# Hybrid decoder step on one core: the expert retrieval's Gelus in groups of four in place of one by one

## The chip, the cores and the metric

The kernel runs on one core of a Trainium2 chip: TensorE (matmuls), VectorE, ScalarE (activation functions), GpSimd and the sync engine SP, with 16 DMA engines between the chip's main memory and the core's SBUF. The metric is the device time of one execution in microseconds; for several executions, the median.

## The reference

The reference is one inference step of a two-layer decoder: layer 0 mixes tokens with a gated delta rule, layer 1 with latent attention, and each layer ends with a PEER block, an expert retrieval. 512 prompt tokens and 8 sample tokens share all weights. The change lies in the PEER block, which is run once per layer:

```python
def peer_ffn(xn, w_q, sub_keys, u_tab, v_tab):        # cut
    q = (x2 @ w_q).reshape(T, PEER_HEADS, 2, PEER_HALF)
    s = jnp.einsum('thpd,hpnd->thpn', q, sub_keys, preferred_element_type=jnp.float32)
    sv, si = lax.top_k(s, PEER_TOPK)
    cand = (sv[:, :, 0, :, None] + sv[:, :, 1, None, :]).reshape(...)
    top_s, top_i = lax.top_k(cand, PEER_TOPK)
    idx = ...                                         # 16 of 16384 experts per token and head
    gate = jax.nn.softmax(top_s, axis=-1)
    def block(args):
        xb, ib, gb = args
        h = jnp.einsum('td,ted->te', xb, u_tab[ib], preferred_element_type=jnp.float32)
        act = jax.nn.gelu(h, approximate=False) * gb
        return jnp.einsum('te,ted->td', act.astype(xb.dtype), v_tab[ib])
```

PEER_HEADS is 8, PEER_TOPK is 16, the model width is 1024, all in float32. So for each token and head 16 rows of `u_tab` and `v_tab` are fetched, one dot product is made with each row of `u`, and the rows of `v` are summed with the weights gelu(dot) x gate.

## The kernel before

The function `peer` walks over 8 heads. One pass over a head has four units, t = 0 to 3, one for each block of 128 prompt tokens (one token per partition). A unit has 16 slots, c = 0 to 15, one for each retrieved expert. The passes 1 to 6 are a hardware loop, the first and the last are written out.

For one slot:

- GpSimd issues an indirect gather (L1011) of one row of `uv` per token, 8 KB (u and v side by side), so 1 MB, into one of 8 ring buffers (`RING = 8`, buffer c mod 8). It waits until TensorE is done with the slot 8 before (`pv`).
- VectorE multiplies the u half by the normed token and sums it to one number per token (L1141, `dot`), into column c of `hs`.
- ScalarE makes Gelu of that column into `hg` (L1059), then the matrix `diag` for this slot (L1063): the gate matrix `gated`, an identity times the gate, scaled by `hg`. It waits for `dot` of this slot.
- TensorE multiplies `diag` by the v half, 2 x 512 columns (L1275), and adds to `po` over the 16 slots. Each multiplication leaves two records in the trace, so a slot has four. Then it signals `pv`.

Between the slots stands other work, in an order written out by hand. On VectorE: behind slot 3 and slot 7 the two halves of the top-k for the next unit (`retrieve`; the first half waits for the scores `pS`), behind slot 11 the sum of the unit before into `x` (L1133) and the next gate matrix `gated` (L1087), behind slot 13 the two halves of the top-k of the 8 sample tokens (first half in unit 0, second in unit 1) and their gates in unit 2. On ScalarE: behind slot 8 (`WEIGH_C = 8`) the exp for the next unit's softmax (L1033, `weigh`), for which the activation table is changed and changed back; in unit 2, behind slots 1 and 13, the copies of the next head's two query halves from PSUM (`queries`, L1028 and L1029), of which the first waits for the score matmuls that TensorE issues at the start of unit 2. On TensorE: at each unit's start the scores for the next unit (L1211), and between the slots the projection of the next head's queries (L1196, L1197), two steps behind slots 3, 7, 11 and 15 of unit 1, one step behind each of the slots 3 to 10 of unit 2. SP loads the 1 MB of query weights of the next head in two halves.

Of the kernel before, what the change touches and what calls it, by code (L numbers as in the profile page):

```python
# [24 lines left out]
ACT = mybir.ActivationFunctionType  # L25
# [9 lines left out]
NT = SEQ // P  # L35
# [14 lines left out]
TOPK = 16  # L50
# [12 lines left out]
def after(eng, *waits):  # L63

    for sem, value in waits:
        if not isinstance(value, int) or value > 0:
            eng.wait_ge(sem, value)
# [41 lines left out]
class Marks:  # L109
# [11 lines left out]
    def at(self, name, i, k):  # L121
        return self.sems[name], i * self.per[name] + k
# [701 lines left out]
WEIGH_C = 8  # L824
# [88 lines left out]
def peer(core, layer, oT, os, w_out):  # L913
# [5 lines left out]
    HALF = D // 2  # L919
    UNITS = NT * H  # L920
    T = NT + 1
    weight, keys, uv = (core.i[f"{n}{layer}"] for n in ("w_peer", "keys", "uv"))
    with Marks(core, "peer", o_w0=16, o_w1=16, gain=16, o_made=2, o_added=2, square=1, mean=1, root=1, inverse=1, row=1, turned=2, copied=1, copied2=1,
               inp=48, w0=16, w1=16, q_first=2, first_out=2, q_made=2, q_out=4, scored=1, top=TOP_STEPS, exped=1, gate=2, spread=1,
               dot=TOPK, gelu=TOPK, diag=TOPK, pv=TOPK, added=1, sscored=1, stop=TOP_STEPS, sexped=1, sgate=2, flip=1,
# [56 lines left out]
        with nc.Block() as block:  # L982
# [39 lines left out]
            def _(act):  # L1022
# [31 lines left out]
                def head(h, first, last):  # L1054
                    for t in range(NT):
                        u, a = NT * h + t, t % 2
                        for c in range(TOPK):
                            after(act, at("dot", u, c + 1))
                            act.activation(hg[a][:, c:c + 1], hs[a][:, c:c + 1], ACT.Gelu).then_inc(s["gelu"], 1)  # L1059
                            after(act, at("gelu", u, c + 1), at("spread", u, 1))  # L1060
                            if c >= RING or t or not first:
                                after(act, at("pv", u, c - RING + 1))
                            act.activation(diag[:, c % RING, :], gated[a][:, c, :], ACT.Copy, scale=hg[a][:, c:c + 1]).then_inc(s["diag"], 1)  # L1063
                            if c == WEIGH_C and not (last and t == NT - 1):
                                weigh(u + 1)
                            if c == WEIGH_C and t == 2:
                                after(act, at("stop", h, TOP_LOW), at("sgate", h, 0))
                                act.activation(ks.e[:, :], ks.tv[:, :], ACT.Exp, bias=ks.low[:, 0:1], accum_out=ks.z[:, 0:1]).then_inc(s["sexped"], 1)
                            if c == 1 and t == 2 and not last:
                                queries(h + 1, 0)  # L1070
                            if c == 13 and t == 2 and not last:
                                queries(h + 1, 1)
# [1140 lines left out]
```

## Time and profile before

| | us |
|---|---|
| runs shown: median of 3 | 4148.74 (4140.13 to 4150.84) |
| profiled execution | 4140.13 |
| its span in the trace | 4138.4 |

| engine | busy us | share of the span |
|---|---|---|
| TensorE matmuls | 3518.4 | 85% |
| VectorE | 2718.4 | 66% |
| GpSimd | 1443.3 | 35% |
| ScalarE | 1189.2 | 29% |

The software DMA queue, which carries the gathers, moved 1133.58 MB of the 1207.99 MB. The retrieval of layer 0 lies between about 700 and 2100 us, that of layer 1 between about 2750 and 4100 us; in them the DMA engines move 400 to 420 GB/s. How to read the rows further down: a timeline row gives an instruction's start and length in microseconds, its engine, line and tiles, how many instructions are merged in it, and in brackets how long the engine had been idle and what ended that. A row of the costliest groups gives busy time, mean nanoseconds of one instruction, then the idle time in front of them and its releaser. The length of a GpSimd DMA row is that of the issue, not of the transfer; a landing shows where VectorE's dot product waited for it.

### The profile page before, as it was taken

The page shows a single profiled execution, that of the slowest core. Times are in us where ns is not written, and L with a number is a line of the kernel's source. Part 1 is how long each engine was busy: PE and PEld are TensorE (multiplying, and loading weights), DVE is VectorE, ACT ScalarE, POOL GpSimd, SP SyncE. Part 2 cuts the span into 40 slices and gives each one's busy share as a digit, 9 for nine tenths or more (in the row PEclk, how much of TensorE's full clock was granted, in tenths as well). Part 3 has the DMA queues.
Part 4 walks back from the last instruction along what each step waited for, and adds up shares of the span by engine and source line. Part 5 has one row for each costly group of instructions (what it writes and reads, how often), then busy time and mean ns, then how long its engine had stood idle before and what let it go on. Part 6 is the DMA issues. An engine that isn't in the chain of part 4 may idle for free. (4 is left out here: it accounts for less than half of the span.)

```text
span 4138.4 us, 46412 instructions
## 1 busy us (share of the span) xinstructions
PE 3518.4 (85%) x13207; PEld 1885.3 (46%) x13207; DVE 2718.4 (66%) x6452; ACT 1189.2 (29%) x3153; POOL 1443.3 (35%) x1196
## 2 busy tenths in 40 slices
PE   7997888889788897888878789898888888888887
PEld 6877884434333343333333467543333343333332
DVE  3665443777778777787724434348778778787885
ACT  2451211233232333233312322113232333232331
POOL 0014320444444444445400011015444444445452
PEclk8998889999999999999879889899999999999998
DMA  2220003899999999999921025439999999999998
GB/s 94 72 79 13 12 12 119 343 419 403 407 406 405 404 414 400 418 395 414 416 108 59 11 116 209 159 117 413 416 409 403 409 409 406 408 406 405 410 417 339
DMA packets 195498, 1207.99 MB, mean 292 GB/s; under 512 B 28744, under 2 KB 40272, under 8 KB 58720
## 3 DMA queue, kind: packets, MB, share of 16 engines
q0 software_dynamic: 153600, 1133.58, 67.0%
q1 hardware_dynamic: 41696, 72.24, 5.2%
q8 instruction: 63, 1.03, 0.1%
q14 instruction: 139, 1.14, 0.1%
HBM read 1197.88 MB, written 7.86 MB: 291 GB/s over the span
## 5 line engine op out<-in xcount | busy, mean ns | idle before, releaser
L1275 PE MATMUL po<-ring,diag 128*128 128x512 f32 x4096 | 2006.0, 638 | 397.8 <-ACT diag L1063 394.3
L1011 POOL DMA_INDIRECT ring<-in_uv,idx x1024 | 1262.3, 1233 | 1656.4 <-PE po L1275 1258.5
L1141 DVE SCALAR_TENSOR_TENSOR ring<-ring,xn 128x1024 f32<-128x1024 f32 x1024 | 1218.2, 1223 | 432.7 <-DMA ring<-in_uv,idx 369.1
L1275 PEld LDWEIGHTS po<-ring,diag 128*128 128x128 f32 x4096 | 784.4, 201 | 1443.8 <-issue 779.4
L1059 ACT ACTIVATE hg<-hs 128x1 f32<-128x1 f32 x1024 | 205.4, 201 | 1710.6 <-DVE ring L1141 1704.0
L1063 ACT ACTIVATE diag<-gated,hg 128x128 f32<-128x128 f32 x1024 | 411.2, 402 | 64.1 <-ACT hg L1059 6.9
L1196 PE MATMUL wide<-xnT,w 128*128 128x512 f32 (+1 forms) x512 | 263.7, 601 | 2.1 <-ACT q L1029 1.5
L292 PE MATMUL acc<-xnT,w 128*128 128x260 f32 x1024 | 230.6, 386 | 0.7 <-ACT inp L413 0.7
L292 PEld LDWEIGHTS acc<-xnT,w 128*128 128x128 f32 x1024 | 196.4, 192 | 38.4 <-issue 7.4
L1197 PEld LDWEIGHTS wide<-xnT,w 128*128 128x128 f32 x512 | 98.5, 192 | 117.2 <-issue 110.1
L1087 DVE TENSOR_TENSOR gated<-const,gate 128x2048 f32<-128x2048 f32 x64 | 146.9, 2296 | 2.2
L1224 PE MATMUL po<-ring,oT 128*128 128x512 f32 x256 | 114.0, 606 | 20.4 <-DMA ring<-in_w_gdn_out 11.1
L1196 PEld LDWEIGHTS wide<-xnT,w 128*128 128x128 f32 x512 | 91.9, 194 | 82.8 <-issue 82.8
L555 POOL TENSOR_TENSOR gU<-const,cols 128x512 f32<-128x512 f32 x8 | 8.4, 1046 | 333.5 <-POOLq L130 293.8
L1607 POOL COPY knh<-kn 128x512 f32 x8 | 4.9, 615 | 317.9 <-POOLq L130 227.8
L764 DVE TENSOR_TENSOR U<-pB,U 128x256 f32<-128x256 f32 x48 | 20.4, 425 | 121.8 <-PE pB L620 121.8
L2034 DVE COPY cT<-b 128x512 f32<-128x512 f32 x64 | 44.2, 690 | 71.2 <-PE b L1856 70.6
L1224 PEld LDWEIGHTS po<-ring,oT 128*128 128x128 f32 x256 | 49.4, 195 | 80.8 <-issue 60.1
L1141 DVE DVE_READ_ACCUMULATOR ring<-ring,xn 128x1 f32 x1024 | 83.2, 81 | 0.0
L1059 ACT ACT_TABLE_LOAD x64 | 82.1, 1283 | 1.1
L1033 ACT ACT_TABLE_LOAD x64 | 82.1, 1283 | 1.1
L1133 DVE TENSOR_TENSOR x<-po,x 128x1024 f32<-128x1024 f32 x64 | 78.1, 1220 | 2.6 <-PE po L1275 2.6
(466 smaller groups left out, 3914.4 us busy)
## 6 DMA issues: line engine op xcount, KB each, us to landing
w<-in_w_gdn SPq DMA_DIRECT2D x32, 512.0 KB, 3.5
w<-in_w_peer SPq DMA_DIRECT2D x32, 512.0 KB
ring<-in_uv,idx POOLq DMA_INDIRECT x1024
out_ssm_s<-states SPq DMA_DIRECT2D x4, 1024.0 KB
ring<-in_w_gdn_out SPq DMA_DIRECT2D x4, 1024.0 KB, 10.7
ring<-in_w_mla_out SPq DMA_DIRECT2D x4, 1024.0 KB, 11.0
wq<-in_w_uq SPq DMA_DIRECT2D x1, 3072.0 KB, 14.9
x<-in_x_prompt SPq DMA_DIRECT2D x1, 2048.0 KB
```

Of the source, the lines that this page charges most:

```text
L292: last = pe.matmul(acc[c % 2][:, r, :], w[:, c, k, :], xnT[:, k, PART * r:PART * r + PART], start=k == 0, stop=k == KD - 1)
L1011: pool.indirect_dma_start(out=ring[:, c % RING, :], out_offset=None, in_=uv, in_offset=bass.IndirectOffsetOnAxis(ap=idx[t % 2][:, c:c + 1] ...
L1033: act.activation(k.e[:, :], k.tv[:, :], ACT.Exp, bias=k.low[:, 0:1], accum_out=k.z[:, 0:1]).then_inc(s["exped"], 1)
L1059: act.activation(hg[a][:, c:c + 1], hs[a][:, c:c + 1], ACT.Gelu).then_inc(s["gelu"], 1)
L1063: act.activation(diag[:, c % RING, :], gated[a][:, c, :], ACT.Copy, scale=hg[a][:, c:c + 1]).then_inc(s["diag"], 1)
L1087: dve.tensor_tensor(gated[b][:, :, :], core.const[:, C_ID:C_ID + 1, :].to_broadcast([P, TOPK, P]), gate[:, :].rearrange("p (c o) -> p c o" ...
L1133: dve.tensor_tensor(core.x[:, t, :], po[t % 2][:, :], core.x[:, t, :], ALU.add).then_inc(s["added"], 1)
L1141: dve.scalar_tensor_tensor(ring[:, c % RING, 0:D], ring[:, c % RING, 0:D], 1.0, xn[:, t, :], ALU.mult, ALU.mult, accum_out=hs[a][:, c:c + ...
L1196: pe.matmul(pq[:, start:], w[:, p, j, :], xnT[:, j, start:SEQ], start=j == 0, stop=j == KD - 1)
L1197: last = pe.matmul(pqs[:, :], w[:, p, j, :], xnT[:, j, SEQ:ROWS], start=j == 0, stop=j == KD - 1)
L1224: last = pe.matmul(po[t % 2][:n, HALF * e:HALF * e + HALF], rows, wo[:, k, HALF * e:HALF * e + HALF], start=k == 0, stop=k == KD - 1)
L1275: last = pe.matmul(po[a][:, HALF * e:HALF * e + HALF], diag[:, c % RING, :], ring[:, c % RING, D + HALF * e:D + HALF * e + HALF], start=c ...
```

## The change

A group is now four slots (`GRP_C = 4`). ScalarE waits for the fourth dot product of a group, makes one Gelu over four columns, and then the four diagonals. The exp for the next unit stands behind the second group (`WEIGH_G = 1`), that is behind slot 7 in place of slot 8. The first copy of the next head's queries stands at the start of unit 2, ahead of its first group, the second at its end. The waits for free `diag` buffers are two per unit, and the semaphore `gelu` counts four per unit in place of 16. The programs of TensorE, VectorE, GpSimd and SP are the same.

```diff
--- before.py
+++ after.py
@@ -821,7 +821,8 @@
 
 
 
-WEIGH_C = 8
+GRP_C = 4
+WEIGH_G = 1
 TOP_STEPS = 27
 TOP_HALF = 10
 TOP_LOW = 18
@@ -917,12 +918,13 @@
 
     nc = core.nc
     HALF = D // 2
+    GRPS = TOPK // GRP_C
     UNITS = NT * H
     T = NT + 1
     weight, keys, uv = (core.i[f"{n}{layer}"] for n in ("w_peer", "keys", "uv"))
     with Marks(core, "peer", o_w0=16, o_w1=16, gain=16, o_made=2, o_added=2, square=1, mean=1, root=1, inverse=1, row=1, turned=2, copied=1, copied2=1,
                inp=48, w0=16, w1=16, q_first=2, first_out=2, q_made=2, q_out=4, scored=1, top=TOP_STEPS, exped=1, gate=2, spread=1,
-               dot=TOPK, gelu=TOPK, diag=TOPK, pv=TOPK, added=1, sscored=1, stop=TOP_STEPS, sexped=1, sgate=2, flip=1,
+               dot=TOPK, gelu=GRPS, diag=TOPK, pv=TOPK, added=1, sscored=1, stop=TOP_STEPS, sexped=1, sgate=2, flip=1,
                flipped=2, rowed=1, sdot=1, sgelu=1, szero=1, sact=2, spv=1, smoved=2, sadded=1,
                **{f"landed{r}": 32 for r in range(RING)}) as s, ExitStack() as ctx:
         at = s.at
@@ -1054,22 +1056,23 @@
                 def head(h, first, last):
                     for t in range(NT):
                         u, a = NT * h + t, t % 2
-                        for c in range(TOPK):
-                            after(act, at("dot", u, c + 1))
-                            act.activation(hg[a][:, c:c + 1], hs[a][:, c:c + 1], ACT.Gelu).then_inc(s["gelu"], 1)
-                            after(act, at("gelu", u, c + 1), at("spread", u, 1))
-                            if c >= RING or t or not first:
-                                after(act, at("pv", u, c - RING + 1))
-                            act.activation(diag[:, c % RING, :], gated[a][:, c, :], ACT.Copy, scale=hg[a][:, c:c + 1]).then_inc(s["diag"], 1)
-                            if c == WEIGH_C and not (last and t == NT - 1):
+                        if t == 2 and not last:
+                            queries(h + 1, 0)
+                        for g in range(GRPS):
+                            after(act, at("dot", u, GRP_C * (g + 1)))
+                            act.activation(hg[a][:, GRP_C * g:GRP_C * g + GRP_C], hs[a][:, GRP_C * g:GRP_C * g + GRP_C], ACT.Gelu).then_inc(s["gelu"], 1)
+                            after(act, at("gelu", u, g + 1), at("spread", u, 1))
+                            for c in range(GRP_C * g, GRP_C * g + GRP_C):
+                                if c == RING or c == 0:
+                                    after(act, at("pv", u, c - RING + GRP_C) if c or t or not first else (s["pv"], 0))
+                                act.activation(diag[:, c % RING, :], gated[a][:, c, :], ACT.Copy, scale=hg[a][:, c:c + 1]).then_inc(s["diag"], 1)
+                            if g == WEIGH_G and not (last and t == NT - 1):
                                 weigh(u + 1)
-                            if c == WEIGH_C and t == 2:
+                            if g == WEIGH_G and t == 2:
                                 after(act, at("stop", h, TOP_LOW), at("sgate", h, 0))
                                 act.activation(ks.e[:, :], ks.tv[:, :], ACT.Exp, bias=ks.low[:, 0:1], accum_out=ks.z[:, 0:1]).then_inc(s["sexped"], 1)
-                            if c == 1 and t == 2 and not last:
-                                queries(h + 1, 0)
-                            if c == 13 and t == 2 and not last:
-                                queries(h + 1, 1)
+                        if t == 2 and not last:
+                            queries(h + 1, 1)
 
                 turns(act, head)
                 act.wait_ge(s["sdot"], NS)
```

ScalarE around the start of unit 2 in the loop over heads, before (`hs`, `hg`, `gated` have two buffers, by unit parity: _323, _325, _321 are unit 1's, _322, _324, _320 unit 2's; `q` is the queries' tile, `wide` their PSUM; REGISTER_ALU rows compute a semaphore's target):

```order
L1059 ACTIVATE hg_325<-hs_323 128x1
L1063 ACTIVATE diag_326<-gated_321,hg_325 128x128
L67 ISA
L1059 ACTIVATE hg_324<-hs_322 128x1
L67 REGISTER_ALU x2
L1063 ACTIVATE diag_326<-gated_320,hg_324 128x128
L67 REGISTER_ALU
L1059 ACTIVATE hg_324<-hs_322 128x1
L67 REGISTER_ALU
L1063 ACTIVATE diag_326<-gated_320,hg_324 128x128
L67 ISA
L67 REGISTER_ALU
L1028 ACTIVATE q_293<-wide_351 128x512
L1029 ACTIVATE q_293<-wide_351 128x8
```

The same place now (four diagonals merged in a row, x4):

```order
L1063 ACTIVATE hg_325<-hs_323 128x4
L67 REGISTER_ALU
L1068 ACTIVATE diag_326<-gated_321,hg_325 128x128 x4
L67 ISA
L67 REGISTER_ALU
L1030 ACTIVATE q_293<-wide_351 128x512
L1031 ACTIVATE q_293<-wide_351 128x8
L67 ISA
L1063 ACTIVATE hg_324<-hs_322 128x4
L67 ISA
L67 REGISTER_ALU x2
L1068 ACTIVATE diag_326<-gated_320,hg_324 128x128 x4
```

Before, the Gelus and diagonals of unit 2's slots 0 and 1 stood ahead of the copies; now the copies stand ahead of all of unit 2's, right behind the last group of unit 1.

The second place, ScalarE around the exp in unit 1 of the loop, before (`e`, `z` are the exp's outputs, `tv`, `low` come from VectorE's top-k behind slot 7; the rows are slots 7, 8, exp, 9):

```order
L67 REGISTER_ALU
L1059 ACTIVATE hg_325<-hs_323 128x1
L1063 ACTIVATE diag_326<-gated_321,hg_325 128x128
L67 REGISTER_ALU
L1059 ACTIVATE hg_325<-hs_323 128x1
L1063 ACTIVATE diag_326<-gated_321,hg_325 128x128
L67 ISA
L67 REGISTER_ALU
L1033 ACT_TABLE_LOAD
L1033 ACTIVATE e_315,z_316<-tv_308,low_314 128x16
L67 REGISTER_ALU
L1059 ACT_TABLE_LOAD
L1059 ACTIVATE hg_325<-hs_323 128x1
L1063 ACTIVATE diag_326<-gated_321,hg_325 128x128
```

and now (the second group's diagonals, exp, third group):

```order
L1068 ACTIVATE diag_326<-gated_321,hg_325 128x128 x4
L67 ISA
L67 REGISTER_ALU
L1035 ACT_TABLE_LOAD
L1035 ACTIVATE e_315,z_316<-tv_308,low_314 128x16
L67 REGISTER_ALU
L1063 ACT_TABLE_LOAD
L1063 ACTIVATE hg_325<-hs_323 128x4
L67 REGISTER_ALU
L1068 ACTIVATE diag_326<-gated_321,hg_325 128x128 x4
```

The exp moved from behind slot 8 to behind slot 7, and what follows it is a Gelu that waits for slot 11's dot product in place of slot 9's.

## Rows read from the trace of the kernel before

**Rows 1.** The page: busy time by engine, and the DMA share in 40 slices.
```profile
PE 3518.4 (85%) x13207; PEld 1885.3 (46%) x13207; DVE 2718.4 (66%) x6452; ACT 1189.2 (29%) x3153; POOL 1443.3 (35%) x1196
...
DMA  2220003899999999999921025439999999999998
```

**Rows 2.** The page: costliest groups of instructions.
```profile
L1275 PE MATMUL po<-ring,diag 128*128 128x512 f32 x4096 | 2006.0, 638 | 397.8 <-ACT diag L1063 394.3
L1011 POOL DMA_INDIRECT ring<-in_uv,idx x1024 | 1262.3, 1233 | 1656.4 <-PE po L1275 1258.5
...
L1059 ACT ACTIVATE hg<-hs 128x1 f32<-128x1 f32 x1024 | 205.4, 201 | 1710.6 <-DVE ring L1141 1704.0
```

**Rows 3.** Windows: engines busy, granted clock, DMA share, GB/s in three stretches.
```profile
3259.00:3427.00 168.00, 142.59 (x341) 62.33 (x340) 132.16 (x327) 51.27 (x152) 80.19 (x64) 0.93 1.00 406
3285.00:3290.00 5.00, 4.94 (x12) 2.19 (x12) 2.98 (x8) 1.29 (x6) 1.47 (x3) 1.00 1.01 423
3340.00:3343.00 3.00, 2.86 (x5) 0.77 (x4) 2.98 (x6) 2.90 (x8) 0.00 (x0) 0.54 1.03 429
```

**Rows 4.** Timeline of VectorE, dot products at L1141: start us, us, instruction.
```profile
3299.83 1.22 DVE L1141 SCALAR_TENSOR_TENSOR ring<-ring,xn 128x1024 f32<-128x1024 f32 x1
...
3311.33 1.22 DVE L1141 SCALAR_TENSOR_TENSOR ring<-ring,xn 128x1024 f32<-128x1024 f32 x1
...
3314.46 1.23 DVE L1141 SCALAR_TENSOR_TENSOR ring<-ring,xn 128x1024 f32<-128x1024 f32 x1 [0.75 <-DMA ring<-in_uv,idx]
...
3319.42 1.23 DVE L1141 SCALAR_TENSOR_TENSOR ring<-ring,xn 128x1024 f32<-128x1024 f32 x1 [1.25 <-DMA ring<-in_uv,idx]
...
3329.36 1.23 DVE L1141 SCALAR_TENSOR_TENSOR ring<-ring,xn 128x1024 f32<-128x1024 f32 x1 [1.25 <-DMA ring<-in_uv,idx]
...
3355.82 1.21 DVE L1141 SCALAR_TENSOR_TENSOR ring<-ring,xn 128x1024 f32<-128x1024 f32 x1
...
3372.55 1.23 DVE L1141 SCALAR_TENSOR_TENSOR ring<-ring,xn 128x1024 f32<-128x1024 f32 x1 [1.27 <-DMA ring<-in_uv,idx]
```

**Rows 5.** Timeline of GpSimd: one gather issued beside other transfers.
```profile
3888.55 2.32 POOL L1011 DMA_INDIRECT ring<-in_uv,idx  x1 [0.30 <-issue]
```

**Rows 6.** Timeline of VectorE: the dot product that waited for its landing.
```profile
3896.32 1.22 DVE L1141 SCALAR_TENSOR_TENSOR ring<-ring,xn 128x1024 f32<-128x1024 f32 x1 [1.24 <-DMA ring<-in_uv,idx]
```

**Rows 7.** Timeline of ScalarE, units 1 and 2 of the same pass.
```profile
3340.74 1.28 ACT L1059 ACT_TABLE_LOAD   x1
...
3357.30 0.40 ACT L1063 ACTIVATE diag<-gated,hg 128x128 f32<-128x128 f32 x1
...
3364.54 0.60 ACT L1028 ACTIVATE q<-wide 128x512 f32<-128x512 f32 x1 [4.47 <-PE pS L1211]
```

**Rows 8.** Timeline of TensorE, the weighted sums (L1275) of units 1 and 2.
```profile
3325.77 7.53 PE L1275 MATMUL po<-ring,diag 128*128 128x512 f32 x16 [0.27 <-ACT diag L1063]
...
3339.06 9.09 PE L1275 MATMUL po<-ring,diag 128*128 128x512 f32 x16 [3.70 <-ACT diag L1063]
...
3356.61 5.29 PE L1275 MATMUL po<-ring,diag 128*128 128x512 f32 x8 [2.87 <-ACT diag L1063]
...
3364.34 7.03 PE L1275 MATMUL po<-ring,diag 128*128 128x512 f32 x16
```

**Rows 9.** Timeline of GpSimd, gathers issued: start us, us to issue.
```profile
3302.81 2.87 POOL L1011 DMA_INDIRECT ring<-in_uv,idx  x1 [8.50 <-PE po L1275]
...
3310.75 1.47 POOL L1011 DMA_INDIRECT ring<-in_uv,idx  x1 [0.30 <-issue]
...
3318.78 0.94 POOL L1011 DMA_INDIRECT ring<-in_uv,idx  x1 [1.04 <-PE po L1275]
...
3328.54 0.94 POOL L1011 DMA_INDIRECT ring<-in_uv,idx  x1 [0.81 <-PE po L1275]
...
3352.80 0.94 POOL L1011 DMA_INDIRECT ring<-in_uv,idx  x1 [1.64 <-PE po L1275]
...
3367.00 0.94 POOL L1011 DMA_INDIRECT ring<-in_uv,idx  x1 [3.33 <-PE po L1275]
```

## The prediction

> **What bounds the kernel now.** I read the page's busy times and slices first. TensorE is busy 85% of the span, but the digits of the DMA row are 9 in all the slices of the two long stretches, and those stretches are the two expert-retrieval layers [rows 1]. The costliest groups say who waits for whom there: GpSimd, which issues the gathers, idles 1258.5 us for TensorE's matmuls at L1275, because a ring slot must be emptied before it is filled again; ScalarE idles 1704 us before its Gelu, waiting for VectorE's dot product [rows 2]. ScalarE is nobody's bottleneck. Then the stretches: one pass over a head (four blocks of 128 tokens, "units" t = 0 to 3, 16 slots each, so 64 gathers of 1 MB) takes 168 us, in which the DMA engines are busy 1.00 at 406 GB/s; in a stretch without a hole they do 423 GB/s [rows 3]. Landings that VectorE waits for come (3329.36 - 3319.42)/4 = 2.485 us apart [rows 4]. So the floor of a pass is 64 x 2.485 = 159.0 us, plus 1 MB of query weights, some 2.5 us at 423 GB/s. The 6.5 us above it are holes. The kernel is bound by the transfers, and the ring of 8 slots covers the compute between landing and refill only just.
>
> How much cover there is: from the end of an issue to its landing, a gather needs some time even when the queue is well fed. The shortest that I find without a hole before it is issue end 3888.55 + 2.32 = 3890.87 to landing 3896.32 = 5.45 us [rows 5, 6]. I call 5.5 us the floor F. By the refill of a slot I mean the gather eight slots further on, into the same buffer. A gather whose issue ends more than 5.5 us ahead of its landing has cover; a delay of its issue costs only what goes beyond that cover.
>
> **What the change does, step by step.** It removes 12 of 16 Gelus per unit (768 in all), which is not on any path. It adds a wait: no diagonal, so no matmul, of a group of four before the dot product of its last slot. Behind that wait stand the four diagonals, TensorE's 16 matmul records, the refill of four slots by GpSimd, and at unit starts the score matmuls. It moves the exp with its two table loads from behind slot 8 to ahead of slot 8, and the copies of the next head's queries from behind slots 1 and 13 of unit 2 to its start and end. TensorE, VectorE, GpSimd and SP keep their order.
>
> I follow one pass. From the start of a group's last dot to its first diagonal's end takes as long as for a single slot: 3355.82 to 3357.30 + 0.40, 1.9 us [rows 4, 7]. Four slots of matmuls take 7.03 us, 1.8 each [rows 8]; the refill begins about 0.8 us after the slot's matmuls (first slot from 3364.34, some 1.9 long, issue at 3367.00) and lasts 0.94 [rows 8, 9]. So the refill of a group's first slot begins 1.9 + 1.9 + 0.8 = 4.6 us after the start of the last dot.
>
> *First and second group of a unit.* Unit 1: last dot of the first group 3319.42, refill at 3324.0 in place of 3318.78, so 5.2 us later. It ends at 3324.9, and that slot lands at 3329.36 + 2.485 = 3331.8: 6.9 us, more than F. Second group: last dot 3329.36, refill 3334.0 in place of 3328.54, ends 3334.9; it lands five landings after 3329.36, at 3341.8: 6.9 us again. Both delays are hidden, cost 0; 1.4 us of cover is left [rows 4, 9].
>
> *Third group.* Its last dot starts at 3299.83 (unit 0), first diagonal at 3301.7, refill 3304.4 to 3305.4. Before, the refill of slot 8 was 3302.81 + 2.87 = 3305.68 at its end, which had been late too, because slot 8 ran at half clock and its issue stretched beside VectorE's work [rows 4, 9]. TensorE idles in front of this group, and in unit 1, after 3.70 us idle, 16 records took 9.09 us where 7.53 is usual, with 0.54 of the clock granted in the first 3 us (mostly the lower level, 1.2 GHz) [rows 3, 8]. If that stays, add 1.6: end at 3307.0. So -0.3 to +1.3 against 3305.68, and this slot had no cover: the next one landed at 3314.46 after a hole. I take +0.7, for units 0 and 3; in unit 1 TensorE's projection matmuls shorten the idle time, 0.2; in unit 2 TensorE is never idle there, 0.
>
> *Fourth group, where the change costs most.* Behind slot 13 VectorE sorts the sample rows: in unit 1 slot 15's dot starts only at 3355.82. Slots 12 and 13 had their matmuls before; now they wait for slot 15. First matmul at 3357.7, at half clock as before (8 records took 5.29 us after 2.87 us idle) [rows 8], so the refill begins at 3360.4 to 3362.0 in place of 3352.80: 7.6 to 9.2 us later. Cover: that slot lands no earlier than 3329.36 + 13 x 2.485 = 3361.7, 7.9 us after its issue ended (3353.74), so 2.4, perhaps 3.4, over F. Loss 4.2 to 6.8 us [rows 4, 9].
> The same chain seen further on: TensorE ends the group at 3357.7 + 7.0 + 1.6 = 3366.3, needs 3364.34 - (3356.61 + 5.29) = 2.4 for projection and score, then ScalarE copies the queries (0.60 and some 0.2, with 0.2 to start) before it may make the first diagonal of unit 2 (0.6): 3370.4 in place of 3364.34, so +6.0. Slot 8's issue moves from 3367.00 to 3373.0; it lands at 3372.55 + 2.485 = 3375.0, 7.1 us after its issue ended, cover 1.6: loss 4.4 [rows 4, 7 to 9]. One chain, two places: the loss is the larger, not the sum. I take 5.0 us per pass. In unit 2 TensorE works without a break, so its slots are late by the same 6 us, which the 5 us of later landings and the cover take up: 0 more. In unit 0 the sort is the short half: slot 15's dot starts at 3311.33, the refill at 3315.9 in place of 3310.75, ends 3316.9 and lands one landing after 3319.42, at 3321.9. That is 5.0 us, 0.5 under F, and the third group's 0.7 has already put this landing off by more: 0 [rows 4, 9].
>
> **The sum.** Per pass 5.0 + 2 x 0.7 + 0.2 = 6.6 us. The last pass of each layer has no queries to project or copy; I take 5.6 there. 14 x 6.6 + 2 x 5.6 = 103.6. At the end of each layer the last slot's matmuls have three others in front of them, 3 us each: 6. Together 110 us. The profiled execution took 4140.13 (span 4138.4): 4250. The median of the runs shown is 8.6 above it: **4258 us**, 2.6% slower.
> Bounds: F is an upper bound on the floor. If the true floor is 1.4 us lower, which no row contradicts, a pass costs 4.4 - 1.4 = 3.0 with nothing in the third group. It costs at most 6.8 + 2 x 1.3 + 0.2 = 9.6. That is 16 x 3.0 = 48 to 16 x 9.6 + 6 = 160: 4197 to 4309.
> The Trainium skill (DMA: Bandwidth & Descriptors, Anatomy of one DMA) fits a gather of this kind by a fixed 2.0 us and the bytes at 436 GB/s, an estimated 4.4 us for 1 MB. The rows show 5.45 with another transfer ahead. By the page's figure each loss in the fourth group would be 1 us smaller, and the sum 16 us lower.
>
> **Rivals.**
> *Queue deep enough, no change.* For it: both first groups keep 1.4 us, and many slots are issued over 10 us ahead. Against it: the fourth group of unit 1 is 7.6 us late with 2.4 to 3.4 of cover. It would need twice that cover. Time 4149.
> *Faster, because the table loads leave the path.* Before, slot 9's diagonal waited behind two loads of 1.28 us and the exp, and the slots refilled next are those with holes. Now the loads lie under VectorE's sort. If the holes come from the loads, all 6.5 us of a pass could go, 104 us; half of them gives 4149 - 52 = 4097. It decides if slot 9's refill comes earlier than before. But slots 8 to 11 now all wait for slot 11's dot at 3299.83, which costs slot 8 its head start; by the times above the refills come out level at best [rows 4, 7].
> Its twin is ScalarE's own time: 768 Gelus of 0.2 us are 154 us, 3995 if they were on the path. The Trainium skill (ScalarE: Activation LUTs, What ACT_TABLE_LOAD costs) gives an ACTIVATE a fixed 186 ns and 0.83 ns per element, so four columns cost what one does; the 201 ns of the Gelu's row agree [rows 2]. The engine waits for the dots 1704 us, so nothing of it is a time of the kernel.
> *Heavier: TensorE at the low clock through more groups.* Bursts of 7 us with 2 to 4 us idle between them are new in units 0, 1 and 3. The low rate shows after 2.87 and 3.70 us [rows 8]. If first and second groups also run at half rate for most of their length (+3.5 us), 3.5 - 1.4 = 2.1 us per unit come through: 3 x 2.1 x 16 = 101, so 4359.
>
> **Chances.** Forecast 0.68, heavier 0.20, no change 0.08, faster 0.04. The range 4180 to 4330 holds the forecast's bounds with 17 to 21 us for what I can't see, and part of the heavier case. A change under 0.3% (12 us) couldn't be told from none. So faster 0.04, same 0.08, slower 0.88.
>
> **What would show it.** A pass should take 174 to 175 us, not 168, with GB/s near 391. Most of the added time should be a stretch of idle DMA at the start of unit 2 (share well under 1), where VectorE waits for landings or for the score at slot 3 of unit 2 some 6 us longer than before. The first and second groups' refills should be 5 us later with no hole. ScalarE's Gelu count is 256, its idle time larger; the granted clock should be at or below 0.92. I am wrong if landings keep 2.485 us through unit 2's start, or if holes stand evenly in all groups (then F is larger than 5.5 or the clock decides).

## The result and the profile after

| | changed kernel | kernel before |
|---|---|---|
| median of 4 runs, us | 4363.81 (4358.91 to 4370.08) | 4148.77 (4140.13 to 4150.84) |
| ratio | 1.0523 [1.0502, 1.0545] | |
| span of the profiled execution, us | 4355.8 | 4138.4 |
| mean granted clock of TensorE | 0.903 | 0.917 |

The change makes the kernel 215 us (5.2%) slower. The forecast was 110 us slower, in a range that ended at 4330: the sign and the kind of cause were right, the size was half of what came. The page of the changed kernel (part 1, a row of part 2, and groups of part 5: busy us, mean ns | idle us before them and what ended it), to be read beside [rows 1, 2]:

```profile
span 4355.8 us, 44204 instructions
...
PE 3574.1 (82%) x13207; PEld 1935.9 (44%) x13207; DVE 2725.2 (63%) x6452; ACT 964.7 (22%) x2385; POOL 1407.0 (32%) x1196
...
PEclk9988879999899898999879889899999899998988
DMA  2220013999999999999921034269999999999997
...
L1278 PE MATMUL po<-ring,diag 128*128 128x512 f32 x4096 | 2049.4, 655 | 561.5 <-ACT diag L1068 558.3
L1013 POOL DMA_INDIRECT ring<-in_uv,idx x1024 | 1224.9, 1196 | 1904.1 <-PE po L1278 1496.4
...
L1063 ACT ACTIVATE hg<-hs 128x4 f32<-128x4 f32 x256 | 52.6, 205 | 1986.8 <-DVE ring L1144 1986.8
```

ScalarE lost 768 Gelus and 225 us of work, and the kernel is slower. TensorE now idles 558 us for a diagonal (394 before) and GpSimd 1496 us for TensorE (1258 before), and the same 4096 matmuls are busy 43 us longer, 655 ns each in place of 638. The DMA row still reads 9 nearly everywhere: tenths are too coarse for a loss of 7% there. Windows show it. Five passes of layer 1, from the first landing of one to the first landing of another (window, its length, busy us by engine, granted clock, DMA share, GB/s), before and then after:

```profile
2935.90:3771.30 835.40, 712.29 (x1703) 311.67 (x1702) 660.23 (x1630) 255.20 (x750) 392.24 (x320) 0.93 1.00 408
```

```profile
3055.50:3953.70 898.20, 722.63 (x1701) 324.28 (x1700) 661.84 (x1630) 184.89 (x510) 380.77 (x321) 0.91 0.95 380
```

That is 167.1 us a pass before and 179.6 after, 408 and 380 GB/s; 174 to 175 us and 391 GB/s had been forecast. A pass is 12.5 us longer, 16 passes make 200 of the 215.

**The place that was forecast.** Start of unit 2 in the changed kernel: TensorE, then VectorE, GpSimd and ScalarE there (start us, us, instruction, idle before and who ended it), and the DMA share of that stretch.

```profile
3307.18 7.13 PE L1278 MATMUL po<-ring,diag 128*128 128x512 f32 x16 [1.03 <-ACT diag L1068]
...
3322.43 9.83 PE L1278 MATMUL po<-ring,diag 128*128 128x512 f32 x16 [6.06 <-ACT diag L1068]
...
3334.18 0.69 PE L1214 MATMUL pS<-sk,q 128*128 x4
```

```profile
3320.49 1.21 DVE L1144 SCALAR_TENSOR_TENSOR ring<-ring,xn 128x1024 f32<-128x1024 f32 x1
...
3334.97 0.50 DVE L872 MAX8 sv<-pS 128x8 f32<-128x128 f32 x2 [8.67 <-issue]
```

```profile
3326.99 0.93 POOL L1013 DMA_INDIRECT ring<-in_uv,idx  x1 [10.96 <-PE po L1278]
```

```profile
3321.74 0.21 ACT L1063 ACTIVATE hg<-hs 128x4 f32<-128x4 f32 x1 [13.74 <-DVE ring L1144]
...
3334.91 0.60 ACT L1030 ACTIVATE q<-wide 128x512 f32<-128x512 f32 x1 [11.65 <-PE pS L1214]
```

```profile
3318.00:3332.00 14.00, 9.56 (x16) 4.16 (x17) 7.97 (x15) 1.49 (x5) 2.55 (x3) 0.76 0.65 251
```

Read in order of time it is the chain of the prediction. Slot 15's dot starts at 3320.49, the one Gelu of the group at 3321.74 after 13.74 us of waiting. TensorE has been idle 6.06 us and needs 9.83 us for four slots, with 0.76 of the clock granted. GpSimd stood 10.96 us before the first refill at 3326.99. The refill's gather lands at 3332.48, 4.6 us after its issue ends at 3327.92, and 7.6 us after the landing ahead of it; the DMA engines, with nothing queued in between, are busy 0.65 of these 14 us. The scores come behind all that, so VectorE waits 8.67 us at the top-k of the next unit, "issue" meaning that the trace names no releaser; over the kernel these waits at L872 are 93.1 us, the longest 8.7, against 21.6 us and 3.0 before.

**The places that were not.** I took from both traces when each gather landed, as a mean over the middle passes of both layers, and grouped the slots by which group's refills they are. Longer intervals between landings than before, us per pass:

| kernel | slots 0-3, fed by third groups | 4-7, fourth | 8-11, first | 12-15, second | sum |
|---|---|---|---|---|---|
| forecast | 1.6 | 5.0 | 0 | 0 | 6.6 |
| changed kernel | 2.5 | 5.5 (4.7 of it in unit 2) | 2.5 | 2.0 | 12.5 |
| x1, sort behind slot 15 | 2.4 | -0.8 | 3.5 | 1.7 | 6.8 |
| x5, sort, fill and copy | -0.5 | 0.9 | 1.3 | 2.3 | 4.0 |
| x9, groups in slots 0-7 | -1.6 | -0.7 | 3.3 | 1.7 | 2.7 |
| x10, groups in slots 8-15 | 6.5 | 4.1 | 0.4 | 0.3 | 11.3 |

(Means over six passes of each layer; the lengths between first landings are means over five and can differ by half a microsecond.) A column says where the delay came out, which is not always where it arose: a slot that comes late can use up cover of the slots behind it, and a delay can take the place of a hole that the kernel before had there, which makes the negative numbers. A single cell moves by half a microsecond or so between versions whose loops are nearly the same.

A late landing need not be idle DMA. From the DMA packets of the same passes, the time of one pass in which the 16 engines idled (as a mean over them) and the rest, in which they moved the same 68 MB:

| kernel | pass, us | idle | busy |
|---|---|---|---|
| kernel before | 167.3 | 0.6 | 166.6 |
| changed kernel | 179.4 | 8.4 | 171.0 |
| x1, sort behind slot 15 | 174.0 | 3.7 | 170.3 |
| x5, sort, fill and copy | 171.4 | 2.1 | 169.3 |
| x9, groups in slots 0-7 | 170.0 | 1.6 | 168.4 |
| x10, groups in slots 8-15 | 178.7 | 10.2 | 168.5 |

The kernel before has next to no idle DMA: the window of [rows 3] has a share of 1.00 at 406 GB/s. What the working calls its holes is almost all transfer at a lower rate than the 423 GB/s of the quiet stretch, not an empty queue. Of what a pass gets longer by the change, 7.8 us are idle DMA and 4.4 are engines that are busy longer with the same bytes.

### The profile page after: what moved, and what is told of

Same layout as the page of the kernel before. It is cut to its first block and busy times, and to the rows that moved or that the text cites. A ratio compares the mean times of both kernels' runs of the same rounds, so it can differ in the third digit from the quotient of the medians.

```text
span 4355.8 us, 44204 instructions
## 1 busy us (share of the span) xinstructions
PE 3574.1 (82%) x13207; PEld 1935.9 (44%) x13207; DVE 2725.2 (63%) x6452; ACT 964.7 (22%) x2385; POOL 1407.0 (32%) x1196
## 5 line engine op out<-in xcount | busy, mean ns | idle before, releaser
L1278 PE MATMUL po<-ring,diag 128*128 128x512 f32 x4096 | 2049.4, 655 | 561.5 <-ACT diag L1068 558.3
L1013 POOL DMA_INDIRECT ring<-in_uv,idx x1024 | 1224.9, 1196 | 1904.1 <-PE po L1278 1496.4
L1278 PEld LDWEIGHTS po<-ring,diag 128*128 128x128 f32 x4096 | 826.8, 209 | 1611.3 <-issue 971.7
L1063 ACT ACTIVATE hg<-hs 128x4 f32<-128x4 f32 x256 | 52.6, 205 | 1986.8 <-DVE ring L1144 1986.8
L1068 ACT ACTIVATE diag<-gated,hg 128x128 f32<-128x128 f32 x1024 | 327.1, 390 | 16.0 <-ACT hg L1063 9.1
L872 DVE MAX8 sv<-pS 128x8 f32<-128x128 f32 x128 | 31.6, 289 | 146.8 <-issue 93.1
L1136 DVE TENSOR_TENSOR x<-po,x 128x1024 f32<-128x1024 f32 x64 | 78.1, 1220 | 13.9 <-PE po L1278 13.9
```

Of the source, the lines that this page charges most:

```text
L1013: pool.indirect_dma_start(out=ring[:, c % RING, :], out_offset=None, in_=uv, in_offset=bass.IndirectOffsetOnAxis(ap=idx[t % 2][:, c:c + 1] ...
L1063: act.activation(hg[a][:, GRP_C * g:GRP_C * g + GRP_C], hs[a][:, GRP_C * g:GRP_C * g + GRP_C], ACT.Gelu).then_inc(s["gelu"], 1)
L1136: dve.tensor_tensor(core.x[:, t, :], po[t % 2][:, :], core.x[:, t, :], ALU.add).then_inc(s["added"], 1)
L1278: last = pe.matmul(po[a][:, HALF * e:HALF * e + HALF], diag[:, c % RING, :], ring[:, c % RING, D + HALF * e:D + HALF * e + HALF], start=c ...
```

## The experiments

Each is the changed kernel, or the kernel before, with the edit shown. "Faster by" is against the changed kernel's 4363.8, from medians.

**x1_sort15.** VectorE sorts the sample rows of unit 1 behind slot 15's dot, so the fourth group need not wait for it.
```diff
-                            if c == 13 and t == 1:
+                            if c == 15 and t == 1:
```


> The changed kernel, with VectorE's second sort of the sample rows in unit 1 behind slot 15 in place of slot 13. The trace of the changed kernel has a pass of 179.6 us against 167.4 before, +12.2; landings show +2.2 of it in unit 0, +2.7 in unit 1, +6.4 in unit 2, +1.3 in unit 3. Theory A (chain): the 6.4 us of unit 2 come from the fourth group of unit 1 waiting for slot 15 behind the sort. Then 4 to 5 us of a pass go, 16 x 4.5 = 72 us: 4364 to about 4290. Theory B (clock: most of the loss is TensorE starting groups at 1.2 GHz after idling): unit 2 still loses some 4 us and the time stays over 4335. Theory C (the copies of the queries ahead of unit 2's first group are the cost): over 4335 too, but with TensorE idle in front of that group.

Measured 4283.06, 1.0315 [1.0266, 1.0363]: faster by 81 us, where the prediction's 5.0 us for 16 passes are 80. ScalarE's wait for the scores falls (the waits of the changed kernel, then of this one: total us, times, longest), and the window of five passes has 174.3 us a pass:

```profile
ACT q L1030 <- PE pS L1214: 130.8, 12, 11.7
```

```profile
ACT q L1030 <- PE pS L1214: 91.6, 10, 10.7
```

```profile
3009.40:3880.90 871.50, 711.13 (x1705) 319.16 (x1704) 661.77 (x1630) 185.34 (x510) 399.37 (x322) 0.94 0.98 392
```

By landings unit 2 loses 0.4 us a pass here and 6.5 in the changed kernel, while units 0, 1 and 3 lose what they lost. The idle DMA of a pass falls by 4.7 us. The chain through the sort is shown, with its size. 134 us of the loss remain without it, and they were forecast at 30.

**x2_fill.** TensorE multiplies by a zero matrix ahead of six groups of a pass, in place of idling; the products add nothing.
```diff
+FILL = {(0, 0): 5, (0, 8): 4, (0, 12): 3, (1, 12): 5, (3, 0): 4, (3, 8): 4}
...
+                            for _ in range(FILL.get((t, c), 0)):
+                                pe.matmul(po[a][:, 0:HALF], zero[:, :], xn[:, 0, 0:HALF], start=c == 0, stop=c == 0)
```


> The changed kernel, with added matmuls of a zero matrix (128x512 into the same accumulation, 0.86 us each, result unchanged) in the stretches where TensorE idles in front of a group: 5, 4 and 3 in front of slots 0, 8, 12 of unit 0, 5 in front of slot 12 of unit 1, 4 and 4 in front of slots 0 and 8 of unit 3. Theory B (clock): the first slots of those groups, 3.0 to 3.65 us now, go back to 1.9 us, the granted clock rises from 0.90 to over 0.93, the losses of units 0, 1 and 3 (6.2 us per pass) and some 1.7 us of unit 2 go: 16 x 6 to 8 us, 4240 to 4270. Theory A (waiting for the fourth dot product is enough by itself): the slots are faster but the refills stay too late, at most 1 us per pass comes back, 4345 to 4364; slower than that if the added matmuls outlast the idle stretches.

Measured 4300.61, 1.0367 [1.0333, 1.0402], between the two times expected: faster by 63 us with more work on TensorE.

```profile
PEclk8998879999999999999979889899999999999998
```

Beside the same row of the changed kernel, nearly all 8s of the two layers' stretches became 9s; the mean clock went from 0.903 to 0.940, and the 4096 matmuls of L1278 (L1283 here) from 2049.4 to 1918.0 us busy. Slots 4 to 7 of unit 2 still lose 3.4 us a pass, where the changed kernel loses 4.7: the wait for the sort stays, only its matmuls are quicker. So the low clock is a cause. This fill lifts the mean clock above the 0.917 of the kernel before, and wins 63 of the 215 us; a fill in other places might win a little more.

**x5_all_three.** x1's sort, a fill of the same kind (23 a pass) and the first copy of the queries behind the first group.
```diff
+FILL = {(0, 0): 5, (0, 8): 4, (0, 12): 2, (1, 0): 2, (3, 0): 4, (3, 4): 2, (3, 8): 4}
...
-                            if c == 13 and t == 1:
+                            if c == 15 and t == 1:
```


> The changed kernel with the sort of unit 1 behind slot 15 (worth 81 us alone), zero matmuls in TensorE's idle stretches (worth 63 us alone, table of counts fitted to the idle stretches of run x1), and the first copy of the queries behind the first group of unit 2. Groups of four stay. If the three causes add up and little is left to the wait for the fourth dot product itself: 4364 - 81 - 63 - some 20 for the copies, about 4200. If clock and chain overlap (the fourth group of unit 1 was at half clock, so both runs undid it): about 4240. If groups of four had no cost of their own it would reach 4150.

Measured 4242.83, 1.0227 [1.0207, 1.0247], clock 0.948: faster by 121 us. The two remedies together give less than 81 + 63. A part of the low clock sat inside the sort's chain: of x2's gain, 1.3 us a pass (4.7 to 3.4), some 21 us in all, is at slots 4 to 7 of unit 2, where x1 leaves no loss. Against x12 below, which lacks the fill alone, the fill is worth 43 us. What it does is seen at the start of unit 3, where no sort stands. VectorE's dots of slots 3 and 11, TensorE and GpSimd in order of time, and a window of 8 us, changed kernel first:

```profile
3375.86 1.23 DVE L1144 SCALAR_TENSOR_TENSOR ring<-ring,xn 128x1024 f32<-128x1024 f32 x1 [1.62 <-DMA ring<-in_uv,idx]
...
3377.98 8.83 PE L1278 MATMUL po<-ring,diag 128*128 128x512 f32 x16 [4.08 <-ACT diag L1068]
...
3381.46 1.90 POOL L1013 DMA_INDIRECT ring<-in_uv,idx  x1 [6.29 <-PE po L1278]
...
3397.88 1.23 DVE L1144 SCALAR_TENSOR_TENSOR ring<-ring,xn 128x1024 f32<-128x1024 f32 x1 [0.84 <-DMA ring<-in_uv,idx]
```

```profile
3378.00:3386.00 8.00, 8.00 (x15) 3.50 (x16) 5.71 (x18) 0.80 (x3) 3.24 (x3) 0.79 0.93 365
```

```profile
3297.00 3.60 PE L1280 MATMUL po<-xn,zero 128*128 128x512 f32 x8
...
3298.84 1.23 DVE L1147 SCALAR_TENSOR_TENSOR ring<-ring,xn 128x1024 f32<-128x1024 f32 x1 [1.25 <-DMA ring<-in_uv,idx]
...
3300.95 7.13 PE L1283 MATMUL po<-ring,diag 128*128 128x512 f32 x16 [0.35 <-ACT diag L1068]
...
3303.71 1.48 POOL L1015 DMA_INDIRECT ring<-in_uv,idx  x1 [5.27 <-PE po L1283]
...
3319.95 1.22 DVE L1147 SCALAR_TENSOR_TENSOR ring<-ring,xn 128x1024 f32<-128x1024 f32 x1
```

```profile
3301.00:3309.00 8.00, 8.00 (x19) 3.66 (x20) 5.69 (x18) 0.77 (x3) 3.74 (x4) 1.00 1.02 419
```

Both show the first group and its refill. Four slots take 8.83 us behind 4.08 us of idling and 7.13 us behind the zero matmuls; granted clock 0.79 and 1.00. From the start of the last dot (slot 3) to the end of the refill of slot 0's buffer: 3381.46 + 1.90 - 3375.86 = 7.50 us, and 3303.71 + 1.48 - 3298.84 = 6.35. That gather lands five landings after the last dot's, at 12.4 us, so 4.9 and 6.1 us after its issue if landings keep their distance, on either side of my F = 5.5. Slot 11's dot still waits for its landing (0.84 us) 22.0 us after slot 3's in the changed kernel, and without a wait 21.1 us after it in x5.

**x9_first_half and x10_second_half.** Groups of four only for slots 0 to 7, or only for 8 to 15; the other slots one by one.
```diff
-GRP_C = 4
-WEIGH_G = 1
+SIZES = [1, 1, 1, 1, 1, 1, 1, 1, 4, 4]
+STARTS = [0, 1, 2, 3, 4, 5, 6, 7, 8, 12]
+WEIGH_G = 7
```
(x10; x9 has 4, 4 and then eight of 1.)

> Groups of four only for slots 0 to 7 (two groups), slots 8 to 15 one by one; the exp behind slot 7; the copies behind the first group and behind slot 13 of unit 2. The prediction's step says these two groups cost nothing (6.9 us from issue to landing are left, more than the floor of 5.5): 4145 to 4160. The trace of the changed kernel has holes of 0.3 us each at slots 8 to 11 and some 0.8 at slot 4, which sum to about 3 us per pass: if the first half makes them by itself, 4180 to 4200.

> Slots 0 to 7 one by one, groups of four for slots 8 to 15; exp behind slot 7; the copies behind slot 1 and behind the last group of unit 2. The prediction puts all of the cost here, above all into the fourth group of unit 1. If the halves are independent, this plus x9 makes the 215 us: 4149 + 180 to 200 = about 4340. If the first half's groups only hurt because they shorten the cover of the second, this is 4280 to 4310 and x9 is near 4149, and their sum stays well under 215.

Measured beside a kernel before of 4146.83: 4193.38 (1.0112 [1.0082, 1.0142]), so +47, and 4325.27 (1.0424 [1.0394, 1.0454]), so +178. Together 225, for a whole of 215; each half's interval is 12 us to either side, so the halves add up as far as can be told. In x9 the mean clock was 0.914, no lower than in the kernel before beside it (0.913 to 0.917). The two differ in kind: over the kernel before, x9 adds 1.0 us of idle DMA and 1.8 of busy time a pass, x10 9.6 and 1.9. Five passes of x9, then of x10, and a row of TensorE in x10:

```profile
2954.00:3810.60 856.60, 708.38 (x1701) 316.80 (x1700) 661.11 (x1630) 222.45 (x630) 399.73 (x320) 0.93 0.99 398
```

```profile
3040.60:3933.20 892.60, 712.87 (x1701) 318.88 (x1700) 660.71 (x1630) 221.29 (x630) 352.19 (x321) 0.90 0.94 382
```

```profile
3256.28 9.86 PE L1279 MATMUL po<-ring,diag 128*128 128x512 f32 x16 [9.20 <-ACT diag L1067]
```

The first two groups, forecast at nothing, cost 47 us. The other two cost 178, where 5.0 + 1.6 a pass had been forecast for them, with the ends 110. The last row is a third group of x10: with single slots ahead of it TensorE is done early and idles 9.20 us, and four slots then take 9.86 us.

**x3_pairs and x7_pairs_copies.** Groups of two (`GRP_C = 2`, `WEIGH_G = 3`); x7 also has both copies of the queries back behind slots 1 and 13.

> The changed kernel with groups of two (eight per unit, exp behind the fourth group, that is behind slot 7 as well; the copies of the queries at the same places as with groups of four). Theory A: slots 12 and 13 no longer wait for the sort, first slots wait 2.5 us in place of 7.5: at most 1 us per pass over the kernel before, 4149 to 4170. Theory B: TensorE's idle stretches are about as short as before, so the clock is back as well: also 4149 to 4170; the two differ in run x2. Theory C (the moved copies): the first pair of unit 2 still waits for them, some 2 to 3 us per pass stay: 4180 to 4200.

> Groups of two, with the copies of the queries back behind slots 1 and 13 of unit 2. Groups of two with moved copies took 4189, 40 over the kernel before, and the landings put 2.35 us per pass (38 us) of it into unit 2, behind the place of the copy. Theory C (the moved copies cost that): 4145 to 4160, the same as before. If the pairs' own wait costs it: 4180 to 4190.

Measured 4188.73 (1.0096 [1.0067, 1.0126]) and 4176.61 (1.0067 [1.0049, 1.0084]), x7 between the two times expected. A wait for one more dot costs 27 us, a wait for three more 215. A part of that distance is the sort: slots 12 and 13 are a pair and stand ahead of it, where a group of four waits for it. Without the sort's chain, in x12 below, groups of four cost 139 us, still five times the pairs' 27 for three times the wait: the loss grows faster than the delay, which fits a cover that hides the first part of it. With pairs the copies' place is worth 12 us.

**x11_copies and x12_sort_copies.** The first copy of the queries behind the first group of unit 2; x12 with x1's sort as well.
```diff
-                        if t == 2 and not last:
-                            queries(h + 1, 0)
...
+                            if g == 0 and t == 2 and not last:
+                                queries(h + 1, 0)
```


> The changed kernel with the first copy of the queries behind the first group of unit 2 in place of ahead of it. In groups of two the moved copies cost 12 us (4189 against 4177). Theory: TensorE comes late out of unit 1's fourth group, and the copies add 1.4 us (score to copy to first diagonal) to that chain: 4364 - 16 x 1.4 = about 4342. If the chain is hidden there: 4355 to 4365.

> The changed kernel with the sort of unit 1 behind slot 15 and the copy behind the first group, TensorE's idle stretches left. Sort alone gave 4283, all three 4243. With the sort gone from the chain the copies should be worth less than in x11: 4270 to 4283. The distance from here to 4243 is then what the clock costs once the chain is gone, 30 to 40 us.

Measured 4363.83 (1.0525 [1.05, 1.055]) and 4285.64 (1.0329 [1.0304, 1.0354]). With groups of four the copy's place is worth nothing, with or without the sort (4363.8 and 4283.1). Without the sort's chain the reason is plain: the first group waits for slot 3's dot anyway, and its matmuls start 0.9 us after the end of that dot in x12, 1.1 in x1 (means). In the changed kernel it is another. Slot 3's dot of unit 2 and TensorE's first group there:

```profile
3325.08 1.21 DVE L1144 SCALAR_TENSOR_TENSOR ring<-ring,xn 128x1024 f32<-128x1024 f32 x1
```

```profile
3336.31 7.13 PE L1278 MATMUL po<-ring,diag 128*128 128x512 f32 x16 [1.44 <-ACT diag L1068]
```

The dot is long done when the scores come, and the copies keep TensorE idle 1.4 us. In x11 it does not idle there, the gather of slot 8 gets 7.1 us between issue end and landing in place of 5.6 (means), and the time does not change, where 4342 was expected if these 1.4 us were on the path. x12 against x5 is the measure of the fill.

**x6_gelu16.** The changed kernel with a Gelu for each slot again, behind the group's wait.
```diff
-                            act.activation(hg[a][:, GRP_C * g:GRP_C * g + GRP_C], hs[a][:, GRP_C * g:GRP_C * g + GRP_C], ACT.Gelu).then_inc(s["gelu"], 1)
...
+                                act.activation(hg[a][:, c:c + 1], hs[a][:, c:c + 1], ACT.Gelu).then_inc(s["gelu"], 1)
```


> The changed kernel with one Gelu per slot again, but all behind the wait for the group's fourth dot product; so 768 Gelus of 0.2 us more, 154 us of ScalarE. Theory: the Gelus are beside the path and the wait is all: ScalarE makes a Gelu and a diagonal in 0.53 us where TensorE needs 1.72 per slot, so 4364 within 12 us. If the saved Gelus were worth something, it would be slower by up to 154 us.

Measured 4361.05, 1.0507 [1.0484, 1.053], no different from 4363.8. The 768 Gelus saved are worth nothing. With the copies' place at nothing in x11 and the exp's in x4, the wait is what is left as the cause of the loss.

**x4_exp7 and x8_before_fill.** The kernel before with the exp behind slot 7; x8 also with a fill ahead of slot 8.
```diff
-WEIGH_C = 8
+WEIGH_C = 7
+FILL = {(0, 8): 6, (1, 8): 4, (3, 8): 6}
```


> The kernel before, with the exp and its two table loads behind slot 7 in place of slot 8, one Gelu per slot. If the holes in front of slots 0 to 2 come from the table loads between slots 8 and 9 (the faster rival of the prediction), up to 3 us per pass go: 4149 - 48 = about 4100. If they come from TensorE's half clock at slot 8 (slot 8's matmuls take 3.7 us and end when slot 9's diagonal is just ready), nothing is gained: 4143 to 4155. This decides too whether the move of the exp is a gain hidden in the change.

> The kernel before with the exp behind slot 7 and zero matmuls in the idle stretch in front of slot 8 (6, 4 and 6 in units 0, 1 and 3). Slot 8's matmuls took 3.4 to 3.8 us at half clock and go to 1.9, slots 9 to 11 follow earlier. If the holes of about 1 us at slots 0 and 1 of the next unit come from that lateness, up to 3 us per pass go: 4100. If they come from GpSimd's issues stretched to 2 to 2.8 us beside VectorE's gate matrix, nothing goes: 4140 to 4155.

Measured 4149.71 (1.0000 [0.9986, 1.0015]) and 4159.07 (1.0017 [1.0005, 1.0028]). The exp's place is worth nothing. In x8 the clock rises to 0.941 and slots 0 and 1 of units 0 to 2 have 8.2 to 9.2 us from issue end to landing in place of 5.3 to 6.7 (means); yet the landing of slot 1 still comes 0.4 to 0.7 us late in those units, and 1.1 in unit 3, as in the kernel before, and the pass is no shorter. So these holes of the kernel before do not go when their gathers are issued earlier. No version that I ran beats the kernel before.

**x13_tail.** The changed kernel with single slots in the last unit of each layer.
```diff
-                        for g in range(GRPS):
+                        size = 1 if last and t == NT - 1 else GRP_C
+                        for g in range(TOPK // size):
...
```


> The changed kernel with only the last unit of each layer taken slot by slot again. Per pass the changed kernel loses 12.2 us, 16 passes 196 us of 215; the rest sits at the ends. From the landing of the last unit's first slot to its last weighted sum it took 56.3 and 56.9 us against 46.1 and 42.8 before. If that tail is the group wait of this unit alone: 4364 - 20 = about 4342. If the tail is late because the units ahead of it are: 4355 to 4365.

Measured 4337.39 (1.0462 [1.0433, 1.0492]) beside 4150.9: faster by 26 us. The last dot of the program and the sum into `x` (L1136; L1139 here), changed kernel and x13:

```profile
4302.53 1.23 DVE L1144 SCALAR_TENSOR_TENSOR ring<-ring,xn 128x1024 f32<-128x1024 f32 x1 [1.26 <-DMA ring<-in_uv,idx]
...
4309.91 1.22 DVE L1176 SCALAR_TENSOR_TENSOR ring<-ring,wide 128x1024 f32<-128x1024 f32 x1 [6.15 <-PE wide L1206]
...
4320.32 1.23 DVE L1136 TENSOR_TENSOR x<-po,x 128x1024 f32<-128x1024 f32 x1 [6.95 <-PE po L1278]
```

```profile
4285.21 1.23 DVE L1147 SCALAR_TENSOR_TENSOR ring<-ring,xn 128x1024 f32<-128x1024 f32 x1 [1.80 <-DMA ring<-in_uv,idx]
...
4293.50 1.23 DVE L1139 TENSOR_TENSOR x<-po,x 128x1024 f32<-128x1024 f32 x1 [2.02 <-PE po L1281]
```

17.8 us from dot to sum with the group, 8.3 without. At an end nothing follows that could hide it, and the sample rows' dots, which wait for TensorE's `wide`, stand behind the group too (6.15 us).

## Why the prediction was wrong

**The mechanism** was right in kind: a group's wait delays refills, late refills leave the DMA engines idle, and the kernel is bound by the transfers. Its measure of which refill is too late was wrong, as the first two groups show, and the 4.4 us a pass by which the engines are busy longer are outside it. Gelus at nothing (x6), the exp's move at nothing (x4) and the copies' move at nothing (x11) were right too, and the rivals "no change" and "faster because the table loads leave the path" are out.

**Fourth group, 5.0 us a pass.** Right: 4.7 us by the landings of unit 2, 81 us by x1 (forecast 80). The cover too was read well: this gather had 7.9 us between issue end and landing before and has 4.6 now (means), so it gave up 3.3, where the working allowed 2.4, perhaps 3.4. The 4.7 us of idle DMA that x1 takes out of a pass are about this term.

**First and second group, cost 0: this step failed.** x9 puts it at 47 us. The landings of the changed kernel put 2.5 + 2.0 us a pass at the slots that these groups feed, 72 us in 16 passes, of which some may come from the late fourth group ahead of them. The working set 6.9 us from issue end to landing against F = 5.5, and took the 1.4 us between them as free. Neither number held.

The 6.9 us were read on rows of unit 1 in which TensorE had not idled: 4.6 us from last dot to refill [rows 8]. But the group's wait itself makes TensorE idle ahead of the first group, 5.3 us in unit 0 and 3.9 in unit 3 (means of the changed kernel; 1.5 and nothing before), and the first slot then takes 3.6 and 3.1 us in place of 1.9 to 2.0. GpSimd's issue of that refill lasted 1.90 us in the rows above and 1.26 as a mean of unit 3, not 0.94. Slot 8's cover came out at 5.4 and 5.6 us.

And 1.4 us over F did not make a refill free. With nothing else in the queue a gather lands 4.6 us after its issue ends (mean of slot 4 of unit 2; 4.4 to 4.8 in twelve passes). In unit 0 of the changed kernel slot 8 lands 4.5 to 4.9 us after its issue in seven of twelve passes, and no more than 2.5 us after the slot ahead of it. Slot 0 of the same unit is 2.0 to 3.1 us later than that in eight of twelve passes, with 6.3 to 7.2 us between issue and landing. So no single F parts free delays from dear ones. The sum counted an empty queue alone. Of x9's loss only 1.0 us a pass is idle DMA, 1.8 us are engines that are busy longer, and for that the working had no term.

How much of this step is the clock? In x5, with TensorE's idle time filled, the slots fed by these groups lose 0.3 us a pass in unit 3 in place of 1.2. x2, whose fill leaves out the second group of unit 3, loses 0.2 at the slots of the first and 1.4 at those of the second, where TensorE idles 2.8 us and the first slot takes 3.2. In units 0 to 2 they lose 3.4 us together, as much as in the changed kernel. At slots 12 to 15 of unit 2 every version with groups of four in slots 0 to 7 loses 0.7 to 1.7 us, x10 without them 0.3. So the clock that the step silently assumed explains unit 3. What makes the rest, and why the engines need longer for the same bytes, no run shows.

**Third group, 0.7 in two units and 0.2 in one: undersized.** 2.5 us a pass came out by the landings, 16 x 2.5 = 40 us against 26. In x10 it is dearer: 178 us less the chain's 81 and the ends' 26, both taken over from x1 and x13, leave 71 for it, and the landings of x10 put 6.5 us a pass there. A likely reason is that TensorE idles 3.9 us ahead of the third group in the changed kernel but 9.2 in x10 (means of units 0 and 3), so the half experiment would make it worse than the whole does. The value taken, 0.7, lay within bounds (-0.3 to +1.3) whose upper end, 1.6 at half clock, was the one to take for idling of this length.

**Ends of layers, 6 us: undersized.** 26 us by x13. I had put 3 us a layer for the matmuls in front of the last slot's, and not looked at what stands behind them.

The terms of the sum as the runs have them: chain 81 (forecast 80), first two groups 47 (0), ends 26 (6), and 61 to 71 us left for the third group (26), by which of the whole, 215, or the two halves, 225, they are taken from. That term is a remainder and not a measurement.

**The rival "heavier"** (4359) was nearest in number. It is right in its cause, low clock in more groups, and x2 shows that cause at work; but it needed 101 us of it, and the fill is worth 63 alone and 43 with the sort gone. What is left in x5, 93 us over the kernel before, is by landings 16 x 3.5 = 56 us in passes (170.9 for 167.4) and 26 in the ends, if these cost there what they do in x13; the last 11, and which wait makes each of the 56, I have not settled. **The sign I named for being wrong**, holes that stand in all groups, is what the table shows, and x5 says that it is not the clock alone.

The Trainium skill (DMA: Bandwidth & Descriptors, Anatomy of one DMA) gave an estimated 4.4 us for F and would have lowered the sum by 16 us. The trace agrees with it to 0.2 us where nothing else is queued, 4.6 us from the end of the issue. The 5.5 of [rows 5, 6] was read beside another transfer and is not the shortest.

## What to carry to other kernels

A wait that collects several results delays the first of them by the whole group, and what that costs is read at the buffer it keeps busy: hold the new issue-to-landing time against the shortest one the trace shows, at every group, and take a margin of one or two microseconds over it as none: here landings came 2 us and more late at 6.3 to 7.2 us, where a gather alone took 4.6. Read the DMA share beside the landings: a late landing at a share of 1.00 is a slow transfer and not an empty queue. Work the delay out at the clock the engine will have after the new idle time, not at the one it has in the rows of before. An engine that idles (ScalarE here, 29% busy) has nothing to give, and batching its work only moves the time at which others may start; groups of two cost 27 us and groups of four 215.

## What was not expected of the hardware

Work that computes nothing can pay: matmuls by zero ahead of six groups took the mean granted clock from 0.903 to 0.940 and 63 us off the time. The same in the kernel before took its clock from 0.917 to 0.941 and gained nothing (x8, +0.17%). That no refill there was waiting for TensorE is the likely reason; no run shows it.

A delay of 0.4 to 1.1 us at the landing of a unit's slot 1 stays with 8 to 9 us between issue and landing, and in the kernel before the engines idle at most 0.1 us of it (means). GpSimd's issue beside VectorE's gate matrix (L1087) took 2.87 us in place of 0.94 [rows 9]; that this makes the delays is only argued, no run took the gate matrix away.
